# New orders at the start and the end of a hybrid attention layer, and six statistics moved into the step loop

### What does this kernel compute?

```python
h = rmsnorm(x, g_pre[layer])
proj = jnp.einsum('btd,de->bte', h, w_in[layer])
(q_a, k_a, v_a, lr_a, z_a, q_b, k_b, v_b, z_b, m_a, m_b) = split_cols(proj)
...
o_a = gla_mixer(...)                       # S = S * exp(b_last) + k_dec^T v, chunk by chunk
o_a = rmsnorm(o_a, g_gla[layer]) * silu(z_a)
y_a = jnp.einsum('bte,ed->btd', o_a, w_branch_gla[layer])
...
o_b = swa_sink_mixer(qb, kb, v_b, sinks) * silu(z_b)
y_b = jnp.einsum('bte,ed->btd', o_b, w_branch_swa[layer])
...
y = gate_a * y_a + gate_b * y_b
out = jnp.einsum('btd,de->bte', y, w_out[layer])
x = x + rmsnorm(out, g_post[layer])
```

### Which lines change?

The key/value job reads only the 64 halo rows that the window needs. Their high and low parts lie side by side as one stationary operand of 128 columns, so the halo takes two matmuls for each depth piece instead of three, and VectorE adds the two halves of the result; the job goes through the depth in two parts, with loads to match. Weight half 1 comes in two loads, and TensorE waits for the first five halves piece by piece (NPIECED). Some splits move to other places of the list. The state updates UP of the two chunks of a tile are made in turn, head by head; GO, mA, yA and out use other banks; VectorE does GO 0 after UP 3. The last output tile is made in two column halves. The first eight preceding tiles' sums of squares are made during zB to yB, behind the other ScalarE work of each job; the last six are loaded and made in steps 0 to 5, and VectorE makes their roots in four parts in steps 6 to 9.

```diff
-plan("kv", banks=(P0, P1))
+plan("kv", banks=(K0, P0, P1))
...
-plan("GO", 1, banks=(M0, M1))
+plan("GO", 1, banks=(P0, P1))
 plan("OA", 0, banks=(K0, D0))
 plan("OA", 1, banks=(M2, M3))
-plan("mA", 1, banks=(P0, P1))
-plan("yA", 0, banks=(M0, M1))
+plan("mA", 1, banks=(M0, M1))
+plan("yA", 0, banks=(P0, P1))
 plan("YT", 0, banks=(K0, D0))
-plan("yA", 1, banks=(P0, P1))
+plan("yA", 1, banks=(M0, M1))
 plan("YT", 1, banks=(M2, M3))
-plan("out", 0, banks=(M0, M1))
-plan("out", 1, banks=(P0, P1))
+plan("out", 0, banks=(P0, P1))
+plan("out", 1, banks=(M0, M1, K0))
...
+VECTOR_ORDER = [job for job in PLAN if job[0] != ("GO", 0)]
+VECTOR_ORDER.insert([job for job, _ in VECTOR_ORDER].index(("UP", 3)) + 1, (("GO", 0), (M0, M1)))
...
+NPIECED = 5
...
-START = "start"
+START, IN_KV, IN_ZB = "start", "in kv", "in zB"
 for _job, _hi, _lo in (
         (("qB", 0), (None, None), (START, None)),
-        (("qB", 1), (("kv",), None), (("kv",), None)),
+        (("qB", 1), (("kv",), None), (("kv",), IN_KV)),
...
-        (("zB", 1), (("KT",), None), (("KT",), None)),
+        (("zB", 1), (("KT",), IN_ZB), (("KT",), ("PT", 0))),
...
-        (("mA", 1), (("GO", 0), ("GO", 0)), (("GO", 0), ("GO", 0))),
+        (("mA", 1), (("GO", 0), ("GO", 0)), (("UP", 2), ("UP", 2))),
...
-        IN_STEPS["hi", ("M", 1 + 3 * _part + _o)] = (_n, 2 * _o)
-        IN_STEPS["lo", ("M", 2 + 3 * _part + _o)] = (_n, 2 * _o)
-STAT_JOBS = [("qB", 0), ("qB", 1), ("zB", 0), ("SC", 2), ("SC", 3), ("mB", 0), ("mB", 1), ("yB", 0)]
+        IN_STEPS["hi", ("M", 5 + 3 * _part + _o)] = (_n, 2 * _o)
+        IN_STEPS["lo", ("M", 6 + 3 * _part + _o)] = (_n, 2 * _o)
+NFIRST = 8
+STAT_JOBS = [("zB", 0), ("zB", 1), ("mB", 0), ("mB", 1), ("yB", 0)]
...
-            go(halo[0][:, :, :], xt[0], own_in[0])
+            for o, kp in enumerate(KPARTS):
+                go(halo_raw[:, kp, :], xh[:, kp, :], halo_in[o])
+                k = slice(o * KH // 2, (o + 1) * KH // 2)
+                go(w_raw[0][:, k, :], w[0, :, k, :], first_in[o])
+                for t in range(NT):
+                    go(own[t][0][:, kp, :], xt[1 + t, :, kp, :], own_in[NT * o + t])
             for o in range(2):
                 k = slice(o * KH // 2, (o + 1) * KH // 2)
-                go(w_raw[0][:, k, :], w[0, :, k, :], first_in[o])
-            for t in range(NT):
-                go(own[t][0][:, :, :], xt[1 + t], own_in[1 + t])
-            load_half(1)
+                go(w_raw[1][:, k, :], w[1, :, k, :], second_in[o])
             load_half(2)
             load_half(3)
-            for t in range(NT + 1):
+            go(x_stat[0][CH:P, :], xn[0, CH:P, :], stat_in[0])
+            for t in range(1, NT + 1):
...
+                if job == ("lr", 0):
+                    load_stat(NFIRST)
+                    load_stat(NFIRST + 1)
+                if job[0] == "K" and NFIRST + job[1] + 2 < NPRE:
+                    load_stat(NFIRST + job[1] + 2)
...
             def key_values(job):
-                for t, (b, c0_) in enumerate(((P0, 0), (P0, 2 * P), (P1, 0))):
-                    pe.wait_ge(own_lo_ok[t], 1)
-                    dst = take(job, b)
-                    toks = (halo, own[0], own[1])[t]
-                    for kt in range(KT):
-                        if t == 0:
-                            pe.wait_ge(first_lo_ok, kt + 1)
-                        ins = three(dst[:, c0_:c0_ + 2 * P], (toks[1][:, kt, :], toks[2][:, kt, :]),
-                                    (piece(w_hi, 0, kt), piece(w_lo, 0, kt)), kt == 0, kt == KT - 1)
-                    if t:
-                        ins.then_inc(full[b], 1)
+                h = BANKS[job][0]
+                for o, kp in enumerate(KPARTS):
+                    pe.wait_ge(halo_lo_ok, o + 1)
+                    dst = take(job, h) if o == 0 else bank[h]
+                    for kt in range(kp.start, kp.stop):
+                        pe.wait_ge(first_lo_ok, kt + 1)
+                        mm(dst[:, 0:2 * P], halo[:, kt, :], piece(w_hi, 0, kt), kt == 0, False)
+                        ins = mm(dst[:, 0:2 * P], halo[:, kt, :], piece(w_lo, 0, kt), False, kt == KT - 1)
+                    if o:
+                        ins.then_inc(full[h], 1)
+                    for t, b in enumerate(BANKS[job][1:]):
+                        pe.wait_ge(own_lo_ok, NT * o + t + 1)
+                        dst = take(job, b) if o == 0 else bank[b]
+                        for kt in range(kp.start, kp.stop):
+                            ins = three(dst[:, 0:2 * P], (own[t][1][:, kt, :], own[t][2][:, kt, :]),
+                                        (piece(w_hi, 0, kt), piece(w_lo, 0, kt)), kt == 0, kt == KT - 1)
+                        if o:
+                            ins.then_inc(full[b], 1)
...
+            def last_tile(job, toks):
+                for c in range(2):
+                    b = BANKS[job][NT - 1 + c]
+                    dst = take(job, b)
+                    cols_ = slice(c * W // 2, (c + 1) * W // 2)
+                    for kt in range(KT):
+                        r = SLOT[chunk_halves(job)[kt // KH]]
+                        ins = three(dst[:, 0:W // 2], [part[:, kt, :] for part in toks],
+                                    (w_hi[r][:, kt % KH, cols_], w_lo[r][:, kt % KH, cols_]), kt == 0, kt == KT - 1)
+                    ins.then_inc(full[b], 1)
...
             def updates(job):
-                c = job[1]
-                t, toks = c // 2, slice(c % 2 * CH, (c % 2 + 1) * CH)
+                t = job[1] // 2
                 for j in range(2):
                     for b in BANKS["vA", j][:NT]:
                         wait_taken(pe, ("vA", j), b)
                 pe.wait_ge(kd_ok, NT)
-                for o, b in enumerate(BANKS[job]):
-                    dst = take(job, b)
+                for o in range(2):
+                    both = [(BANKS["UP", 2 * t + c][o], take(("UP", 2 * t + c), BANKS["UP", 2 * t + c][o]))
+                            for c in range(2)]
                     for h in (2 * o, 2 * o + 1):
-                        ins = mm(dst[:, h % 2 * DV:(h % 2 + 1) * DV], kd_own[t][toks, h * DK:(h + 1) * DK],
-                                 v_own[t][toks, h * DV:(h + 1) * DV])
-                    ins.then_inc(full[b], 1)
+                        for c, (b, dst) in enumerate(both):
+                            toks = slice(c * CH, (c + 1) * CH)
+                            ins = mm(dst[:, h % 2 * DV:(h % 2 + 1) * DV], kd_own[t][toks, h * DK:(h + 1) * DK],
+                                     v_own[t][toks, h * DV:(h + 1) * DV])
+                            if h % 2:
+                                ins.then_inc(full[b], 1)
...
+                        if (job, t) == (("zB", 0), 0):
+                            for n in [n for n in HI_BEFORE if HI_BEFORE[n] == IN_ZB]:
+                                split_half(n)
...
+                    if NFIRST + s < NPRE:
+                        square_rows(NFIRST + s)
...
+                        if j and t == NT - 1:
+                            A(junk[:, W:W + W // 2], bank[banks[t]][:, 0:W // 2], ACT.Square,
+                              accum_out=third_sum[:, :]).then_inc(third_sum_ok, 1)
+                            wait_full(act, job, banks[NT])
+                            A(junk[:, W + W // 2:2 * W], bank[banks[NT]][:, 0:W // 2], ACT.Square,
+                              accum_out=esum[:, t, j:j + 1]).then_inc(esq_ok, 1)
...
+            def late_rates(s):
+                dst = rs[:, NT + 1 + NFIRST:NST]
+                mean, t = nw[0][:, 0:NPRE - NFIRST], nw[1][:, 0:NPRE - NFIRST]
+                if s == 6:
+                    dve.wait_ge(sq_ok, NST)
+                    link(TS(mean, ssum[:, NT + 1 + NFIRST:NST], 1.0 / D, EPS, ALU.mult, ALU.add))
+                    link(TS(t.bitcast(i32), mean.bitcast(i32), 1, None, ALU.arith_shift_right))
+                    link(TS(dst.bitcast(i32), t.bitcast(i32), -1, 0x5F3759DF, ALU.mult, ALU.add))
+                elif s in (7, 8):
+                    link(newton(mean, t, dst))
+                elif s == 9:
+                    newton(mean, t, dst).then_inc(rs_ok, 1)
...
+                    for n in [n for n in LO_BEFORE if LO_BEFORE[n] == IN_KV]:
+                        split_half(n)
+                    for t, b in enumerate(banks):
                         wait_full(dve, job, b)
-                        rotate(bank[b][:, c:c + P], t, 2, turn[0][:, t * P:(t + 1) * P], kvn[:, t, 0:P])
-                        ins = TS(kvn[:, t, P:2 * P], bank[b][:, c + P:c + 2 * P], rs[:, t:t + 1], None, ALU.mult)
+                        toks, kv = slice(0, P), bank[b][:, 0:2 * P]
+                        if t == 0:
+                            toks, kv = slice(CH, P), turn[1][CH:P, 0:2 * P]
+                            V.tensor_copy(kv, bank[b][0:CH, 0:2 * P]).then_inc(halo_sum_ok, 1)
+                            dve.wait_ge(halo_sum_ok, 1)
+                            TT(kv, kv, bank[b][CH:P, 0:2 * P], ALU.add).then_inc(empty[b], 1)
```

(134 more changed lines are left out.)

71 lines of the change are left out of this document (41 added, 30 removed).

### Where does the old version spend its time?

One profiled execution on the slowest core, in us unless ns is written; L12 is line 12 of the kernel. 1 busy time (PEld: TensorE's weight loads), 2 busy tenths in 40 slices (PEclk: granted clock), 3 DMA queues, 4 the chain that ended last, 5 costly groups with the idle time before them and its releaser, 6 DMA issues. The chain is left out here.

```text
span 484.6 us, 6823 instructions; the slowest of 8 cores (480.3 to 484.6 us)
## 1 busy us (share of the span) xinstructions
PE 460.0 (95%) x2548; PEld 381.9 (79%) x2548; DVE 330.0 (68%) x588; ACT 261.9 (54%) x486; POOL 19.7 (4%) x39
## 2 busy tenths in 40 slices
PE   1799989989999999999999999999999999999995
PEld 1778868878887888888888888888888987788884
DVE  2599768877677777998888863452652458796743
ACT  3684769977555445645655533541654435445451
POOL 5800000000000000000000000000000000000020
PEclk9989999999999999999999999999999999999998
DMA  6976965396911441232112145322154244229502
GB/s 189 330 281 202 336 253 183 80 327 245 326 54 43 137 147 67 72 103 85 67 66 82 50 143 216 134 93 66 41 183 168 88 173 174 87 88 347 212 7 88
DMA packets 17169, 73.10 MB, mean 151 GB/s; under 512 B 2160, under 2 KB 2416, under 8 KB 12016
## 3 DMA queue, kind: packets, MB, share of 16 engines
q1 hardware_dynamic: 17136, 72.66, 43.9%
HBM read 71.60 MB, written 1.05 MB: 150 GB/s over the span
## 5 line engine op out<-in xcount | busy, mean ns | idle before, releaser
L1197 DVE SCALAR_TENSOR_TENSOR w_lo<-w_raw,col_s,w_hi 128x512 fp32r<-128x512 f32 (+1 forms) x128 | 85.6, 733 | 34.2 <-ACT w_hi L955 34.1
L640 PE MATMUL bank<-w_hi,own_hi 128*128 128x512 f32 (+1 forms) x240 | 94.1, 392 | 5.0 <-DVE w_lo L1197 3.1
L640 PE MATMUL bank<-w_lo,own_hi 128*128 128x512 f32 (+1 forms) x240 | 92.3, 385 | 0.0
L955 ACT ACTIVATE w_hi<-w_raw,col_s 128x512 fp32r<-128x512 f32 (+1 forms) x128 | 79.8, 704 | 23.0 <-DMA w_raw<-in_w 22.9
L640 PE MATMUL bank<-w_hi,own_lo 128*128 128x512 f32 (+1 forms) x240 | 90.2, 385 | 0.0
L640 PEld LDWEIGHTS bank<-w_hi,own_hi 128*128 128x128 f32 x240 | 45.5, 190 | 15.0 <-DVE w_lo L1197 5.1
L640 PEld LDWEIGHTS bank<-w_lo,own_hi 128*128 128x128 f32 x240 | 45.4, 189 | 9.0
L640 PEld LDWEIGHTS bank<-w_hi,own_lo 128*128 128x128 f32 x240 | 45.4, 190 | 8.3
L640 PE MATMUL bank<-w_hi,pre_t_hi 128*128 128x512 f32 x112 | 44.6, 398 | 0.0
L640 PE MATMUL bank<-w_lo,pre_t_hi 128*128 128x512 f32 x112 | 43.8, 391 | 0.0
L640 PE MATMUL bank<-kd_hi,row_hi 128*128 128x512 f32 x112 | 43.7, 390 | 0.0
(11 more groups left out here) (208 smaller groups left out, 815.7 us busy)
## 6 DMA issues: line engine op xcount, KB each, us to landing
w_raw<-in_w SPq DMA_DIRECT2D x40, 1024.0 KB, 6.1
pre_stat<-in_xn SPq DMA_DIRECT2D x14, 512.0 KB, 8.2
pre_t_raw<-in_xt SPq DMA_DIRECT2D x14, 512.0 KB, 3.3
row_raw<-in_xn SPq DMA_DIRECT2D x28, 256.0 KB, 2.6
x_stat<-in_xn SPq DMA_DIRECT2D x3, 512.0 KB, 20.7
w_raw<-in_w SPq DMA_DIRECT2D x2, 512.0 KB, 8.2
own_raw<-in_xt SPq DMA_DIRECT2D x2, 512.0 KB, 10.7
x_end<-in_xn SPq DMA_DIRECT2D x2, 512.0 KB, 8.1
```

What stands on the lines that cost most here:

```text
L640: return nc.tensor.matmul(dst, weights, moving, start=start, stop=stop)
L955: ins = A(piece(w_hi, n, k), piece(w_raw, n, k), ACT.Copy, scale=g)
L1197: ins = STT(piece(w_lo, n, k), piece(w_raw, n, k), g, as_f32(piece(w_hi, n, k)), ALU.mult, ALU.subtract)
```

### How long did it take before?

| | before |
|---|---|
| time, median of 3 runs (lowest to highest) | 489.64 us (488.37 to 500.19) |
| profiled execution, its time / span of its slowest core | 486.42 / 484.6 us |
| TensorE busy | 460.0 us (95%) |
| VectorE busy | 330.0 us (68%) |
| ScalarE busy | 261.9 us (54%) |
| DMA | 73.10 MB, 151 GB/s over the span |

### Did it help?

Run time went up by 0.57%.

The changed kernel takes 491.26 us (median of 8 runs, 489.38 to 506.09), the kernel before 489.21 us (median of 8 runs). The ratio is 1.0057, with a 95% interval of 1.0036 to 1.0078: it is slower by about half a per cent, where 482.5 us was forecast.

What follows compares the result with a forecast made beforehand. The prediction took TensorE to set the time, busy 460.0 of 484.6 us. It summed 4 + 1.5 + 0.3 and about 1 us to about 7 us off 489.6, forecasting 482.5 us, range 477.5 to 488.

Steps and rivals of the forecast that it cites:

- The six moved squares and the late roots cost little: In the steps: VectorE and ScalarE have room, so the moved squares and late roots cost little; no size in us given.
- qB (the first query projection) starts 5 to 6 us earlier, and 4 us of that lead are kept: At the start: earlier first product, eight fewer halo products, no 3.06 us wait; qB 5 to 6 us earlier, 4 us kept.
- VectorE's wait for ScalarE behind the queries goes, and smaller waits in branch B give 1 us: Behind the queries VectorE's 3.56 us wait goes as squares move; smaller waits before 112 us give about 1 us.
- State updates, 1 to 2 us: In the state updates: interleaving row halves may bring 16 records from 2.96 towards 1.95 us, twice, saving 1 to 2 us.
- The divided last tile, 0.3 us: At the kernel's tail: dividing the last output tile saves perhaps 0.3 us.
- The other side: In the steps: ordered squares and roots delay the decay chain 0.5 to 1 us in some ten steps; about 492 us.

### Why was the prediction wrong?

The main cause of the slower time is the place of the first two of the six moved squares, in steps 0 and 1. Each was put at the end of a step's ScalarE work, ahead of the small copy of the low-rank factors that the next step needs, and the copy starts only when the square is done (at 140.17 us on the slowest core, 1.87 us after the token split ahead of the square). The copy waits for the first square's transfer (0.8 us on the slowest core, nothing on one core, up to 2.5 us on another) and 1.06 us for the square. TensorE then stands 0.6 to 3.2 us, by core, and on cores where this is short another 1.1 us behind the second square, whose data had come in time on every core. On seven of the eight cores part of the next products then runs at half its clock. From the first decay sum to the fourth preceding tile a core takes 41.7 to 44.3 us (median 42.8) instead of 39.0. With the six squares made one step later in a place where ScalarE is idle, their loads moved with them and nothing else changed, it is 38.9 to 39.0 us again on every core, and the kernel takes 487.1 us where the changed kernel takes 490.8 and the kernel before 486.0 on the same chip.

Point by point:

- **The six moved squares and the late roots cost little, as there is room in the steps.** This step failed: the squares cost 3.8 us there (median of the cores), and 3.6 us of the time. There is room: ScalarE was busy 70.88 of 128 us in the kernel before. But room is an average, and a wait is made by what stands ahead of what in one list. The late roots did cost nothing: from the fourth preceding tile to the first state update both kernels take 221.08 us.
- **qB (the first query projection) starts 5 to 6 us earlier, and 4 us of that lead are kept.** This failed too, and accounts for the larger part of the gain that did not come: 6 us of the 11 us between a forecast gain of 7 and a loss of 4 us. The eight halo products fewer and the waits by pieces did start qB earlier, by 1.9 us in the median of the cores (22.57 to 20.67 us) and not by 5 to 6, for weight half 1 came hardly earlier: ScalarE begins on it at 16.46 instead of 16.92 us, and on three cores only at 19.6 to 20.3 us. That loads would come no later was the mistake. The changed kernel moves 222 to 253 GB/s over its first 24 us, the kernel before 254 to 277, and its first sum of squares begins at 28.28 us instead of 26.13. VectorE begins on these sums 1.9 us later (31.94 instead of 30.04 us), and its list from there to the last query rotation, without a pause in both kernels, is 24.95 us instead of 23.83, as it now adds the halo's two halves (0.9 us). So the last rotation ends 3.0 us later, TensorE waits for it, and as about 1 us was free there before (2.2 us on the slowest core), the queries are turned 2.0 us later: the lead is not 4 but -2.0 us. Loading the same data in whole transfers turned them 1.4 us earlier, and 2.1 us earlier with the squares later (55.50 against 57.56 us), at 245 to 264 GB/s; what that gives in the time of the kernel stays open. The Trainium skill, page "DMA: Bandwidth & Descriptors", section "Bandwidth", gives larger transfers a higher efficiency. The direction agrees with the rates here, 222 to 253 against 245 to 264 GB/s.
- **VectorE's wait for ScalarE behind the queries goes, and smaller waits in branch B give 1 us.** Right in kind, and larger: the two stretches of branch B are 1.67 and 2.48 us shorter. With all statistics back in their old places 3.6 of these 4.1 us were gone, so they come from the squares taken out of branch B, not from the other new orders. But 1.6 us were lost ahead of step 0, where two squares stand ahead of the copies of attention output and TensorE waits 1.35 us behind them on every core; with the statistics back this loss was gone.
- **State updates, 1 to 2 us.** Right for the updates, too much for the time: each of the two groups of 16 records takes 2.00 instead of 2.96 us. On the slowest core TensorE then waits 1.89 us for branch A's normalised output, which it did for 0.4 us before, presumably because VectorE now makes the first state's normalisation behind the second tile's updates (no run put that order back). Of the gain 0.7 us is left at the transposes of that output (26.61 instead of 27.33 us).
- **The divided last tile, 0.3 us.** The tail behind TensorE's end on the slowest core is 488.3 - 483.1 = 5.2 us instead of 5.5, but the last projection takes 0.3 us longer (23.12 instead of 22.81 us), so nothing is left.
- **The other side.** The prediction named one danger: squares and roots in an ordered list hold up the decay chain by 0.5 to 1 us in each of some ten steps, use up the lead, and give about 492 us. The squares did hold it up, but not so: the loss is 2.7 to 5.3 us by core and lies in the first few steps, part of it waiting and part the clock behind the wait, and the roots cost nothing. That 491.26 us came out close to 492 is luck, as there was no lead to use up. The danger was left outside the range, which ended at 488 us.

### What carries over to other kernels?

Before work is moved into a stage with idle time, find where in that engine's list the idle time lies, and put the work directly ahead of the wait that makes it; six squares at the ends of steps and six ahead of a wait cost the same busy time and differed by 3.6 us of the whole. A wait of TensorE can cost more than its length, as the products after it may run at half the clock: with the same 2.7 to 2.8 us of waits in the first steps, a core whose clock fell lost 4.8 us and one whose clock did not fall 2.7 us. And this start, fed by transfers, was not sped up by cutting them small: compare the rate over the first microseconds, on all cores, before counting on earlier data.

### What did the runs show of the hardware?

Half the clock (1.2 instead of 2.4 GHz) followed single waits of 1.1 to 3.2 us behind a long dense stretch, on seven of the eight cores of the changed kernel: on core 2, which stood 2.7 us, the window from 140 to 144 us shows 0.50. Core 4 waited 1.25 and 1.09 us, and its clock stayed at 1.00. From the first decay sum to the fourth preceding tile core 2 took 43.79 us and core 4 41.66 us, with 2.74 and 2.80 us of waits (39.0 us in the kernel before). The Trainium skill, page "TensorE: Matmul & The Clock Gate", section "HAM oscillation — how this bites in real kernels", tells how waits let the gate fall to half rate, so that the products behind them run cold. The granted clock of core 2, 0.50, agrees.

Neighbouring cores are not fed alike. In the changed kernel one core of each pair (0 and 1, 2 and 3, and so on) began its first sum of squares 1.9 to 3.4 us after the other; in the kernel before the difference was 1.0 to 1.7 us, with whole loads alone 0.0 to 0.9 us, and with whole loads and the squares later 0.4 to 2.1 us. The slowest core sets the time, so a late neighbour can cost; no run here shows how much. The Trainium skill, page "HBM Reference", section "Specifications (TRN2)", says that the two cores of a pair share the bandwidth of their memory. Why one core of a pair gets its data later no run here shows.

Interleaving products that use the upper and the lower 64 rows, in the state updates, cut 16 records from 2.96 to 2.00 us, with the same operands.
